# Expert weights in whole 4 MB transfers from the fourth pair on

## The diff under test

From the fourth pair's refills on, the gate, up and down weights of an expert each come in one 4 MB transfer of 128 rows of 32 KB. In DRAM the two halves of a row now lie together, so the first pairs' 2 MB transfers read 16 KB out of each 32 KB row. The gate and up buffers of p = 1 are made contiguous. A whole buffer is refilled when its second half is used (`gate_full`, `up_full`, `down_full`). The order of refills is gate, up, down for three pairs, gate, down, up for one, then down, gate, up to the end. TensorE waits once for each whole transfer; the last expert's down weights still come in two halves.

```diff
-EARLY, BETWEEN = 4, 8
+HALVES = 4
...
+        whole_gate = [slots[:, 0:2 * SLOT], mid[:, 0:2 * SLOT]]
+        whole_up = [slots[:, 2 * SLOT:4 * SLOT], gains_late[:, G_PAD:G_PAD + 2 * SLOT]]
+        whole_down = slots[:, 4 * SLOT:6 * SLOT]
...
             def load_gate(k, p, e):
-                load_piece(w_gate[p][k], w_gu[bass.ds(e, 1), 0, k], gate_loaded[p][k])
+                load_piece(w_gate[p][k], w_gu[bass.ds(e, 1), 0, :, 4 * k * D:4 * (k + 1) * D], gate_loaded[p][k])
...
-            with sp.Fori(0, EARLY) as pair:
+            with sp.Fori(0, HALVES - 1) as pair:
                 for p in range(2):
                     g = 2 * pair + p
                     gate_pieces(g, p, (g + 2) & (E - 1))
                     up_pieces(g, p, (g + 2) & (E - 1))
                     down_pieces(g + 1, (g + 1) & (E - 1))
...
+            def load_whole(dst, src, arrived):
+                sp.dma_start(dst, src.rearrange("o p n -> p (o n)")).then_inc(arrived, 16)
...
+            def next_gate(g, p, e):
+                sp.wait_ge(gate_full, g + 1)
+                sp.nop(nofuse=True)
+                load_whole(whole_gate[p], w_gu[bass.ds(e, 1), 0], gate_loaded[p][1])
...
+            def next_down(g, e):
+                sp.wait_ge(down_full, g + 1)
+                sp.nop(nofuse=True)
+                load_whole(whole_down, w_dn[bass.ds(e, 1)], down_loaded[1])
+
+            for g in (2 * HALVES - 2, 2 * HALVES - 1):
+                next_gate(g, g % 2, g + 2)
+                if g % 2 == 0:
+                    down_pieces(g + 1, g + 1)
+                else:
+                    next_down(g, g + 1)
+                next_up(g, g % 2, g + 2)
+            with sp.Fori(HALVES, more_pairs) as pair:
                 for p in range(2):
                     g = 2 * pair + p
...
-                    down_pieces(g + 1, (g + 1) & (E - 1))
-                    gate_pieces(g, p, (g + 2) & (E - 1))
-                    up_pieces(g, p, (g + 2) & (E - 1))
+                    next_down(g, (g + 1) & (E - 1))
+                    next_gate(g, p, (g + 2) & (E - 1))
+                    next_up(g, p, (g + 2) & (E - 1))
             down_pieces(2 * more_pairs + 1, E - 1)
...
-            def expert(pair, p, last=False, first=False):
+            def expert(pair, p, last=False, first=False, whole=True):
...
+                if whole:
+                    arrived = [[s[1]] * 2 for s in (gate_loaded[p], up_loaded[p], down_loaded)]
...
-    a["w_gate_up"] = a["w_gate_up"].reshape(E, 2, 4, P, 2, D).transpose(0, 4, 1, 3, 2, 5).reshape(E, 2, 2, P, 4 * D)
-    a["w_down"] = a["w_down"].reshape(E, 2, 4, P, D).transpose(0, 1, 3, 2, 4).reshape(E, 2, P, 4 * D)
+    a["w_gate_up"] = a["w_gate_up"].reshape(E, DC, P, 2, D).transpose(0, 3, 2, 1, 4).reshape(E, 2, P, DC * D)
+    a["w_down"] = a["w_down"].reshape(E, DC, P, D).transpose(0, 2, 1, 3).reshape(E, P, DC * D)
```

More of the change, by code:

```diff
@@ L173, in layer_kernel @@
         hres = sb("hres", TT * D)
-        xm = sb("xm", SLOT)
+        gains_late = sb("gains_late", G_PAD + 2 * SLOT)
+        gT, late = gains_late[:, 0:G_PAD], gains_late[:, G_PAD:G_PAD + SLOT]
+        xm = gains_late[:, G_PAD + SLOT:G_PAD + 2 * SLOT]
         xn, memo = xm[:, 0:TT * D], xm[:, TT * D:2 * TT * D]
-        gains_late = sb("gains_late", G_PAD + SLOT)
-        gT, late = gains_late[:, 0:G_PAD], gains_late[:, G_PAD:G_PAD + SLOT]
         aT = late[:, 0:DC * S]
@@ L395, in load_piece @@
                 sp.dma_start(dst.rearrange("p c n -> p (c n)"), src.rearrange("o p n -> p (o n)")).then_inc(arrived, 16)
+            def load_whole(dst, src, arrived):
+                sp.dma_start(dst, src.rearrange("o p n -> p (o n)")).then_inc(arrived, 16)
             def load_gate(k, p, e):
-                load_piece(w_gate[p][k], w_gu[bass.ds(e, 1), 0, k], gate_loaded[p][k])
+                load_piece(w_gate[p][k], w_gu[bass.ds(e, 1), 0, :, 4 * k * D:4 * (k + 1) * D], gate_loaded[p][k])
             def load_up(k, p, e):
-                load_piece(w_up[p][k], w_gu[bass.ds(e, 1), 1, k], up_loaded[p][k])
+                load_piece(w_up[p][k], w_gu[bass.ds(e, 1), 1, :, 4 * k * D:4 * (k + 1) * D], up_loaded[p][k])
             def load_down(k, e):
-                load_piece(w_down[k], w_dn[bass.ds(e, 1), k], down_loaded[k])
+                load_piece(w_down[k], w_dn[bass.ds(e, 1), :, 4 * k * D:4 * (k + 1) * D], down_loaded[k])
             wait_filled(sp, "memkv", HEADS - 1)
@@ L451, in _, with next_up @@
                     down_pieces(g + 1, (g + 1) & (E - 1))
-            with sp.Fori(EARLY, BETWEEN) as pair:
+            sp.wait_ge(rounds_ready, 1)
+            more_pairs = sp.value_load(nit[0:1, 0:1], min_val=E // 2 - 1, max_val=S // SEATS * E // 2 - 1)
+            def next_gate(g, p, e):
+                sp.wait_ge(gate_full, g + 1)
+                sp.nop(nofuse=True)
+                load_whole(whole_gate[p], w_gu[bass.ds(e, 1), 0], gate_loaded[p][1])
+            def next_up(g, p, e):
+                sp.wait_ge(up_full, g + 1)
+                sp.nop(nofuse=True)
+                load_whole(whole_up[p], w_gu[bass.ds(e, 1), 1], up_loaded[p][1])
+            def next_down(g, e):
+                sp.wait_ge(down_full, g + 1)
+                sp.nop(nofuse=True)
+                load_whole(whole_down, w_dn[bass.ds(e, 1)], down_loaded[1])
[7 more added lines that the diff above has]
+            with sp.Fori(HALVES, more_pairs) as pair:
                 for p in range(2):
                     g = 2 * pair + p
-                    gate_pieces(g, p, (g + 2) & (E - 1))
-                    down_pieces(g + 1, (g + 1) & (E - 1))
-                    up_pieces(g, p, (g + 2) & (E - 1))
[L459 to L467, removed]
+                    next_down(g, (g + 1) & (E - 1))
+                    next_gate(g, p, (g + 2) & (E - 1))
+                    next_up(g, p, (g + 2) & (E - 1))
             down_pieces(2 * more_pairs + 1, E - 1)
@@ L876, in expert @@
                     pe.wait_ge(xg_ready, 2 * pair + 2)
-                by_pair, by_expert = 16 * pair + 16, 16 * g + 16
+                by_pair, by_expert = (16 * pair + 16,) * 2, (16 * g + 16,) * 2
+                if whole:
+                    arrived = [[s[1]] * 2 for s in (gate_loaded[p], up_loaded[p], down_loaded)]
+                    if last:
+                        arrived[2], by_expert = down_loaded, (16 * 2 * HALVES + 16, 16 * g + 16)
+                else:
+                    arrived = [gate_loaded[p], up_loaded[p], down_loaded]
                 if first:
@@ L881, in expert @@
                 else:
-                    projection(p, bank_a, w_gate[p], gate_loaded[p], (by_pair, by_pair), gate_used, gate_full)
+                    projection(p, bank_a, w_gate[p], arrived[0], by_pair, gate_used, gate_full)
                     pe.wait_ge(res_ready, g)
@@ L887, in expert @@
                 bias(1, p, bank_b)
-                projection(p, bank_b, w_up[p], up_loaded[p], (by_pair, by_pair), up_used, up_full)
+                projection(p, bank_b, w_up[p], arrived[1], by_pair, up_used, up_full)
                 if first:
@@ L913, in expert @@
                 pe.wait_ge(actT_ready, g + 1)
-                half_rows(bank_d, lambda c: actT[:, c % 4, c // 4, :], w_down, down_loaded, (by_expert, by_expert),
-                          down_used, down_full)
+                half_rows(bank_d, lambda c: actT[:, c % 4, c // 4, :], w_down, arrived[2], by_expert, down_used, down_full)
                 if not last:
@@ L918, in expert @@
                     bias(0, 1 - p, bank_a)
-            expert(0, 0, first=True)
-            expert(0, 1)
+            expert(0, 0, first=True, whole=False)
+            expert(0, 1, whole=False)
+            with pe.Fori(1, HALVES) as pair:
+                for p in range(2):
+                    expert(pair, p, whole=False)
             pe.wait_ge(rounds_ready, 1)
             more_pairs = pe.value_load(nit[0:1, 0:1], min_val=E // 2 - 1, max_val=S // SEATS * E // 2 - 1)
-            with pe.Fori(1, more_pairs) as pair:
+            with pe.Fori(HALVES, more_pairs) as pair:
                 for p in range(2):
```

## The program it belongs to

```python
for e in range(N_EXPERTS):                 # 32, D_EXPERT = D_MODEL = 1024
    gu = t @ w_gate_up[e] + b_gate_up[e]   # 1024 x 2048
    gate = jnp.minimum(gu[:, :D_EXPERT], SWIGLU_LIMIT)
    up = jnp.clip(gu[:, D_EXPERT:], -SWIGLU_LIMIT, SWIGLU_LIMIT)
    act = gate * jax.nn.sigmoid(SWIGLU_ALPHA * gate) * (up + 1.0)
    y = y + gates[:, e:e + 1] * (act @ w_down[e] + b_down[e])   # 1024 x 1024
```

## The kernel as it stood

| | |
|---|---|
| median of 3 runs | 1152.53 us |
| profiled execution, its time and its span | 1147.54 us, 1145.8 us |
| TensorE matmul busy | 1096.2 us, 96% of the span |
| VectorE, ScalarE busy | 21%, 15% |
| mean TensorE clock granted | 0.996 |
| read from HBM | 432.66 MB, 379 GB/s over the span |
| TensorE waiting for weights by DMA, 300 to 900 us | no row |
| the same, 900 to 1146 us | 6.1 + 2.3 + 1.2 + 0.4 = 10.0 us |
| the chain that ended last, by engine | PE 78%, DMA 13%, DVE 6% |

### Profiler output for the unedited kernel

How to read it: one execution, slowest core, us unless ns; L and a number is a source line. 1 busy time by engine, 2 the same in 40 slices (tenths; PEclk the granted TensorE clock), 3 DMA queues, 4 the chain that set the end, 5 groups by cost and what they waited for, 6 DMA issues and landing times.

```text
span 1145.8 us, 13277 instructions
## 1 busy us (share of the span) xinstructions
PE 1096.2 (96%) x5246; PEld 479.9 (42%) x5246; DVE 244.3 (21%) x643; ACT 167.9 (15%) x345; POOL 4.1 (0%) x11
## 2 busy tenths in 40 slices
PE   8999998999999999999999999999999999999986
PEld 4878746634343434343434343434343333333421
DVE  1236623321111111111121111212121212121102
ACT  1315503210101101010101010101010101010101
POOL 0000100000000000000000000000000000000000
PEclk9999999999999999999999999999999999999998
DMA  9456148489999999999999999999999999999995
GB/s 371 169 220 256 57 176 339 180 320 429 429 428 428 427 427 430 430 430 427 426 429 430 430 429 427 426 430 429 429 428 427 428 430 428 429 429 427 428 427 213
DMA packets 32021, 434.01 MB, mean 379 GB/s; under 512 B 3808, under 2 KB 4192, under 8 KB 6272
## 3 DMA queue, kind: packets, MB, share of 16 engines
q1 hardware_dynamic: 31424, 431.63, 89.3%
q10 hardware_dynamic: 576, 2.10, 0.5%
HBM read 432.66 MB, written 1.05 MB: 379 GB/s over the span
## 4 chain that ended last, share of the span: by engine, by line
PE 78%; DMA 13%; DVE 6%; issue 1%; SPq 1%; ACT 0%; DVEq 0%; ACTq 0%
PE bank L811 49%; PE bank L493 11%; DMA mid<-in_w_gate_up 8%; PE bank L800 4%; PE bank L824 4%; DMA xm<-in_w_gate_up 4%; PE bank L792 2%; DVE work L1328 2%; DVE work L1325 2%; DVE work L1326 2%; PE bank L904 2%; DMA slots<-in_w_rest 1%; PE bank L482 1%; PE bank L694 1%; PE bank L683 1%
## 5 line engine op out<-in xcount | busy, mean ns | idle before, releaser
L811 PE MATMUL bank<-slots,work 128*64 128x512 f32 x2016 | 447.7, 596 | 6.3 <-DMA slots<-in_w_gate_up 6.1
L811 PEld LDWEIGHTS bank<-slots,work 128*64 128x64 f32 x2016 | 141.2, 137 | 294.8 <-issue 277.1
L1316 DVE TENSOR_SCALAR work<-bank 128x512 f32<-128x512 f32 x32 | 22.1, 692 | 485.3 <-PE bank L811 481.7
L811 PE MATMUL bank<-mid,work 128*64 128x512 f32 x512 | 113.5, 593 | 2.3 <-DMA mid<-in_w_gate_up 2.3
L1325 DVE TENSOR_SCALAR work<-bank 128x512 f32<-128x512 f32 x32 | 22.1, 692 | 227.5 <-PE bank L811 227.5
L824 PE MATMUL bank<-work 64*128 64x512 f32 x256 | 67.9, 628 | 0.7 <-ACT work L1547 0.7
L811 PEld LDWEIGHTS bank<-mid,work 128*64 128x64 f32 x512 | 36.3, 137 | 76.7 <-issue 69.7
L800 PE MATMUL bank<-work,aug 128*64 128x512 f32 x256 | 66.6, 599 | 0.0
L811 PE MATMUL bank<-xm,work 128*64 128x512 f32 x256 | 57.7, 593 | 1.2 <-DMA xm<-in_w_gate_up 1.2
L792 PE MATMUL bank<-work,hres 128*128 128x128 f32 x480 | 58.5, 275 | 0.0
L811 PE MATMUL bank<-gains_late,work 128*64 128x512 f32 x256 | 57.7, 593 | 0.4 <-DMA gains_late<-in_w_gate_up 0.4
(11 more groups left out here) (202 smaller groups left out, 684.3 us busy)
## 6 DMA issues: line engine op xcount, KB each, us to landing
slots<-in_w_gate_up SPq DMA_DIRECT2D x64, 2048.0 KB, 24.4
slots<-in_w_down SPq DMA_DIRECT2D x64, 2048.0 KB, 17.6
mid<-in_w_gate_up SPq DMA_DIRECT2D x32, 2048.0 KB, 25.1
xm<-in_w_gate_up SPq DMA_DIRECT2D x16, 2048.0 KB, 28.5
gains_late<-in_w_gate_up SPq DMA_DIRECT2D x16, 2048.0 KB, 24.2
slots<-in_w_qk SPq DMA_DIRECT2D x1, 4096.0 KB, 26.0
slots<-in_w_mem_kv SPq DMA_DIRECT2D x1, 4096.0 KB, 14.4
slots<-in_w_o SPq DMA_DIRECT2D x1, 4096.0 KB, 22.5
```

What stands on the lines that cost most here:

```text
L811: mm = nc.tensor.matmul(b[64 * n:64 * n + 64, :], lhsT(c), w[c // 4][:, c % 4, n * 512:(n + 1) * 512], start=(first and c == 0), stop=(c = ...
L1316: V.tensor_scalar(zg, bank[A_BANK][:, :], LIMIT, None, ALU.min).then_inc(gate_ready, 1)
```

## Measured

Run time went up by 0.99%.

The changed kernel takes 1161.47 us, median of 4 runs (1160.0 to 1163.58), against 1150.74 us for the kernel before, the median of its own 4 runs beside them (1148.75 to 1154.4). The medians differ by 10.7 us; the ratio of the runs is 1.0099, slower, with a 95% interval of 1.0078 to 1.0121. The profiled execution spans 1160.0 us, 14.2 us more than before.

A forecast was written before the change was run, and what follows sets the result against it. Transfers bound the kernel before, TensorE the changed loop: 1152.5 us less 10.0 us of TensorE's waits, with about 1 us back for leftovers, gave 1143 us, range 1137 to 1156.

The forecast's parts named there:

- Who sets the pace: Expert loop: transfers 29.3 us per expert against TensorE's 27.9; with the change 28.0, so TensorE sets the pace.
- I take 450: Expert loop's transfer rate: 450 GB/s, up from 428, after 461 in the load of w_o behind w_mem_q.
- A gap in the transfers near the fourth pair then costs nothing: Refills near the fourth pair: the 8 to 9 us slack holds, so a transfer gap there costs 0 us.
- The tail stays as it is: End of the kernel: the tail, like TensorE's own work, stays unchanged; no time added.
- The slack of 8 to 9 us in the loop: From pair 4 on, down, gate and up weights land 8 to 9 us before use, despite whole-buffer refills.
- The way to the other side: Expert loop: long packets bring at most 429 GB/s, waits 24 us instead of 10, about 1166 us; slower: chance 0.14.

## Looking back

### Why the prediction was wrong

**The main cause.** The change slowed the kernel by 10.7 us mainly because it left the transfer engines idle for 10.7 us, near 456 to 461 and 479 to 486 us, in a kernel whose end follows the last transfer. Between 400 and 500 us they moved 382 GB/s where they had moved 428. With the order of refills switched as early as the change does it, and nothing else changed, the rate there was 397 GB/s and the kernel took 8.3 us more (1158.35 against 1150.1 us); with the switch and the whole transfers moved to pair 8 that hole closed and 1151.7 us were measured. With the early switch and whole-buffer refills but transfers of 2 MB the hole stayed, at 380 GB/s. So it comes from when the refills are issued: by these traces about 7.2 us from the early order, and 3.5 us from refilling only whole buffers just there. That loss and hole have the same size is partly chance. The end also waits for the whole of the last up weights (3.4 us), a stretch near 250 us is 1.7 us longer, and against that stand 4 to 5 us for a slightly better rate.

**Who sets the pace (right for before, wrong for after).** The prediction found that one expert needs 29.3 us of transfers and 27.9 us of TensorE, and that TensorE runs on its lead until about 900 us. That was right. It then put the new loop at 28.0 us of transfers and so at TensorE's pace. The rate rose only from 428 to 432 GB/s, so an expert needs 29.1 us, and the transfers go on setting the end.

**The rate (the step that failed first).** "I take 450" rested on 461 GB/s in an 8 us stretch of another load. That stretch (87 to 95 us) was too short to read a rate from. The profile books a 32 KB packet in one lump, each engine takes 1.2 us for one, and the lumps of the 16 engines fall together. The times of the packets booked in those 8 us add up to more than 16 engines have:

```profile
q1 hardware_dynamic: 148, 3.67, 106.8%
```

461 / 1.068 is 432 GB/s. Nor were they all long rows: 133 packets above 8 KB held the 3.69 MB, 27.7 KB each on average. The same two loads over 14 us:

```profile
DMA packets 264, 6.08 MB, mean 434 GB/s; under 512 B 20, under 2 KB 20, under 8 KB 20
```

With 434 in place of 461 the prediction would have had the right pace (29.0 us for an expert's 12.58 MB). The page "DMA: Bandwidth & Descriptors" of the Trainium skill, section "Where 436 GB/s comes from", puts the ceiling of 16 ports on the SBUF side at 435 GB/s; the 428 before and 432 after agree with it, and 461 as a lasting rate does not. The same section says that for such a load the HBM side binds, at some 358 GB/s; the 428 to 432 GB/s measured here are above that, and the measurement decides.

**"A gap in the transfers near the fourth pair then costs nothing" (wrong, and the largest term of the loss).** The gap was foreseen and priced at zero, which holds only if TensorE sets the pace afterwards. Since it doesn't, the gap moved the end in full: with the early order alone the last up weights landed 7.5 us later for a hole of 7.2 us. TensorE shows it only later, as 19.1 us of waits for weights in place of 10.0.

**"The tail stays as it is" (wrong by 3.4 us).** The last up projection has 32 matmuls (7.11 us) behind the landing of its weights where it had 16 (3.68 us).

**The slack of 8 to 9 us in the loop (held at first, then used up).** The prediction gave each whole buffer 8 to 9 us between its landing and its use. Up to 600 us TensorE waits for no weights. After that the slack is gone, as an expert's transfers take 29.1 us and its matmuls 27.9. Refilling whole buffers has no cost of its own there that shows: with the whole transfers from pair 8 on the ratio to the kernel before is 1.0017 (0.9993 to 1.004).

**The way to the other side.** The prediction named it: no better rate, and 1166 us. Its condition nearly came true (432 GB/s where it said no more than 429), but that its time was near is luck, as its sum was of a different kind. It counted 24 us of waits from a lag that grows and a slack that is used up, and left out the hole; 19.1 us of waits were measured. In a kernel bound by transfers a shorter sum serves: bytes over rate, plus every moment in which the queue is empty, plus what stands behind the last landing.

### What to carry to other kernels

When transfers set the end, ask of a new refill schedule whether the queue ever runs dry, above all where one order gives way to another, and price each empty microsecond in full even where the compute engine doesn't notice it. Tying refills to a later event is free only once the queue is longer than the delay: the same switch cost about 11 us of idle transfers at pair 4, and 1.3 and 3.2 us in two executions that made it at pair 8. Read a rate over a stretch many packets long. Look at the last transfers that anything waits for: halves in place of the whole last up weights took back about 1.8 of 3.4 us by the traces, within the noise of the times.

### What the runs showed of the hardware

Rows of 32 KB in place of 16 KB were worth 0.7% of rate here (51.74 against 51.39 MB in the same time). In 700 to 820 us, the kernel before and then the changed one:

```profile
DMA packets 3533, 51.39 MB, mean 428 GB/s; under 512 B 396, under 2 KB 396, under 8 KB 396
```

```profile
DMA packets 1787, 51.74 MB, mean 431 GB/s; under 512 B 208, under 2 KB 208, under 8 KB 208
```

Without the small completion packets that is 3137 packets of 16 KB and 1579 of 32 KB in 120 us, so with 16 engines 0.61 us and 1.22 us for one: the time goes with the bytes, and halving the number of packets saved under a per cent of it. The page "Perfetto Trace Analysis" of the Trainium skill, section "DMA Optimizations", has both sides of this: larger DMAs use the bandwidth better, and smaller ones may let some work start sooner. It says the second of DMA engines that are mostly idle, which these are not. Here the longer rows gained 4 to 5 us, and waiting for whole buffers cost 3.5 us in the hole and 3.4 us at the end.

TensorE's clock dips near 250 us in every profiled execution, while it is busy. The granted clock is the third figure from the end of a row. In 250 to 260 us, before and then after:

```profile
250.00:260.00 10.00, 10.00 (x44) 3.14 (x42) 0.00 (x0) 0.60 (x1) 0.00 (x0) 0.91 0.87 336
```

```profile
250.00:260.00 10.00, 10.00 (x30) 2.82 (x30) 0.00 (x0) 0.03 (x1) 0.00 (x0) 0.66 0.72 283
```

0.66 is a mix of the levels 2.4 and 1.2 GHz. The four matmuls ahead of the first down projection, and that projection, which takes 7.04 us at full clock, before and then after:

```profile
246.73 2.03 PE bank L868 x4
248.75 8.55 PE bank L811 x32
```

```profile
249.40 3.06 PE bank L890 x4
252.45 9.21 PE bank L833 x32
```

Together that is 10.58 us before and 12.27 after. It was 10.57 us with the early order alone, and 12.27 in each of the four other kernels, which have the change's layout in DRAM, its contiguous buffers and its TensorE loop. So 1.7 us of the 4.4 that the changed kernel is behind at 258 us go with something that these kernels share; which part of it was not tried. The other 2.7 us vary from execution to execution: with the change but 2 MB transfers the same refill came at 255.53 us, 1.4 us behind. The ten timed runs of whole transfers from pair 8 went from 1148.7 us at a mean clock of 0.997 to 1158.18 at 0.988.
